# GLU columns and out-projection computed with the tokens in four phases, and put back in order by the engines that read the results

**Profiler page.** How to read it: one execution, slowest core, us unless ns; L and a number is a source line. 1 busy time by engine, 2 the same in 40 slices (tenths; PEclk the granted TensorE clock), 3 DMA queues, 4 the chain that set the end, 5 groups by cost and what they waited for, 6 DMA issues and landing times.

```text
span 3889.7 us, 54962 instructions; the slowest of 8 cores (3837.0 to 3889.7 us)
## 1 busy us (share of the span) xinstructions
PE 3264.2 (84%) x15368; PEld 1452.8 (37%) x15368; DVE 2162.8 (56%) x3594; ACT 2019.8 (52%) x3459; POOL 1024.0 (26%) x786
## 2 busy tenths in 40 slices
PE   1166887888879998998989998989899899989997
PEld 0122333433334343443434343444434343434333
DVE  3024555556556565656566565656666665656563
ACT  0026455454555646555565556565565656465542
POOL 0102323233232322322132323223232323223232
PEclk9977999899989999999999999999999999999787
DMA  9965865568555444433344453434344453433242
GB/s 180 166 155 142 190 164 141 148 157 190 142 159 172 138 160 131 134 111 124 117 145 161 141 171 119 132 110 131 112 164 145 142 169 118 138 111 124 84 136 92
DMA packets 188693, 551.05 MB, mean 142 GB/s; under 512 B 21488, under 2 KB 29168, under 8 KB 182256
## 3 DMA queue, kind: packets, MB, share of 16 engines
q1 hardware_dynamic: 167824, 476.07, 37.6%
q0 software_dynamic: 20576, 71.48, 11.9%
HBM read 549.92 MB, written 69.01 MB: 159 GB/s over the span
## 4 chain that ended last, share of the span: by engine, by line
PE 55%; DVE 14%; DMA 12%; issue 8%; ACT 8%; POOL 1%; SPq 0%; DVEq 0%; ACTq 0%; POOLq 0%
PE PU L528 18%; PE PU L542 12%; PE PM L417 8%; PE PM L382 6%; PE PM L480 5%; DVE ACC L991 4%; DMA YF<-mod_c 4%; DVE YF L1011 3%; ACT VN L669 3%; DVE ACC L994 2%; PE PM L405 2%; PE SM L374 2%; DMA up_b<-WU 2%; DVE YM L822 1%; DMA WU<-up_c 1%
## 5 line engine op out<-in xcount | busy, mean ns | idle before, releaser
L528 PE MATMUL PU<-HTF,WU 128*128 128x512 bf16 x5632 | 1337.4, 397 | 150.1 <-DVE ZT L998 120.0
L528 PEld LDWEIGHTS PU<-HTF,WU 128*128 128x128 bf16 x5632 | 561.0, 101 | 894.9 <-issue 355.8
L1171 POOL TENSOR_TENSOR AT<-ACC 128x512 bf16<-128x512 f32 x352 | 452.2, 1285 | 1400.4 <-ACT ACC L768 1399.8
L991 DVE SCALAR_TENSOR_TENSOR ACC<-PU,PV,ACC 128x511 f32<-128x511 f32 x704 | 525.0, 746 | 429.6 <-ACT ACC L763 420.4
L763 ACT ACTIVATE ACC<-PU,PV 128x512 f32<-128x512 f32 x704 | 536.8, 774 | 409.7 <-PE PU L528 402.4
L542 PE MATMUL PU<-AT,WD 128*128 128x512 bf16 x2816 | 661.8, 394 | 42.0 <-DMA WD<-down_c 39.0
L994 DVE SCALAR_TENSOR_TENSOR ACC<-PU,PV,ACC 128x510 f32<-128x510 f32 x704 | 527.1, 749 | 75.0 <-DVE ACC L991 1.8
L542 PEld LDWEIGHTS PU<-AT,WD 128*128 128x128 bf16 x2816 | 281.1, 100 | 397.6 <-issue 126.6
L382 PE MATMUL PM<-HTM,WA 128*128 128x512 bf16 x1408 | 350.2, 399 | 26.0 <-ACT HTM L603 17.6
L947 DVE SCALAR_TENSOR_TENSOR YM<-YM,DV,SSM 128x512 f32<-128x512 f32 x128 | 183.2, 1500 | 320.2 <-ACT SSM L586 320.2
L417 PE MATMUL PM<-HC,WA 128*128 128x512 bf16 x1488 | 334.8, 383 | 11.3 <-DMA WA<-dg_b 11.3
(11 more groups left out here) (131 smaller groups left out, 2761.3 us busy)
## 6 DMA issues: line engine op xcount, KB each, us to landing
WU<-up_b SPq DMA_DIRECT2D x308, 512.0 KB, 3.3
WD<-down_b SPq DMA_DIRECT2D x224, 352.0 KB, 3.1
WA<-w_in_b SPq DMA_DIRECT2D x154, 256.0 KB, 2.7
WA<-dg_b SPq DMA_DIRECT2D x144, 256.0 KB, 3.0
WA<-w_out_b SPq DMA_DIRECT2D x112, 256.0 KB, 2.6
YF<-mod_c POOLq DMA_DIRECT2D x24, 1024.0 KB, 12.4
WU<-up_c POOLq DMA_DIRECT2D x44, 512.0 KB, 7.8
up_b<-WU SPq DMA_DIRECT2D x44, 512.0 KB, 6.1
```

The lines of the kernel that those rows point to most:

```text
L528: mm = pe.matmul(PU[:, pair, g, :], lhsT=WU[:, i % RU, kc, g * 128:(g + 1) * 128], rhs=HTF[:, kc, :], start=kc == 0, stop=kc == 7)
L991: n = step(v.scalar_tensor_tensor(out=acc[:, g, 1:T], in0=PU[:, pair, g, 0:T - 1], scalar=fw(1, jj), in1=acc[:, g, 1:T], op0=ALU.mult, op1 ...
L1171: g.tensor_tensor(out=AT[:, j - 1, :], in0=acc[:, 0, :], in1=acc[:, 1, :], op=ALU.mult).then_inc(g_at, 1)
```

**Timings so far.**

- time, median of 3: 3855.15 us (3850.18 to 4014.99)
- the profiled execution's own time: 3891.26 us
- its span, slowest core: 3889.7 us (cores 3837.0 to 3889.7)
- PE busy: 3264.2 us, 84%
- DVE busy: 2162.8 us, 56%
- ACT busy: 2019.8 us, 52%
- POOL busy: 1024.0 us, 26%
- mean granted TensorE clock, per core: 0.935 to 0.940
- chain that ended last, by engine: PE 55%, DVE 14%, DMA 12%, issue 8%, ACT 8%

**Reference program.**

```python
h = rms_norm(x, mix_pre_g[l]) * (1.0 + sc1) + sh1
z = h @ w_in[l]                      # 1024 -> 1792
z_a, z_b, z_c = jnp.split(z, [2 * SGU_WIDTH, 2 * SGU_WIDTH + 2 * CONV_WIDTH], axis=-1)
y_a = spatial_gating(jax.nn.gelu(z_a), ...)
y_b = conformer_conv(z_b, ...)       # a, g = split(z_b); h = a * sigmoid(g); causal depthwise conv (31); LayerNorm; silu
y_c = multiscale_pool(z_c, ...)
y = jnp.concatenate([rms_norm(y_a, ga), rms_norm(y_b, gb), rms_norm(y_c, gc)], axis=-1)
y = y @ w_out[l]                     # 1024 -> 1024
x = x + g1 * rms_norm(y, mix_post_g[l])
...
u = causal_depthwise_conv(h @ ffn_up[l], ffn_conv_w[l], ffn_conv_b[l])
ug, uv = jnp.split(u, 2, axis=-1)
y = (jax.nn.gelu(ug) * uv) @ ffn_down[l]
x = x + g2 * rms_norm(y, ffn_post_g[l])
```

**Change tried.** The matmuls of the six GLU blocks and of the eight out-projection blocks read their tokens in the order 0, 4, 8, ..., 508, 1, 5, ..., 509, 2, ..., 3, ... and so write a block whose columns stand in that order, contiguously. The tanh of the gate keeps it. The GLU product, the square and the copy of an out-projection block read PSUM (and TH) contiguously and write to SBUF with a step of four elements, which puts the tokens back in order.

```diff
@@ in_block (TensorE)
-                    mm = pe.matmul(out, lhsT=w[:, kc, :], rhs=HTM[:, kc, :], start=kc == 0, stop=kc == 7)
+                    if p < 6:
+                        mm = pe.matmul(out.rearrange("p (r q) -> p r q", r=4), lhsT=w[:, kc, :], rhs=HTM[:, kc, :].rearrange("p (q r) -> p r q", r=4),
+                                       start=kc == 0, stop=kc == 7)
+                    else:
+                        mm = pe.matmul(out, lhsT=w[:, kc, :], rhs=HTM[:, kc, :], start=kc == 0, stop=kc == 7)
@@ out-projection (TensorE)
-                        mm = pe.matmul(out, lhsT=w[:, kc, :], rhs=YT[:, kc, :], start=kc == 0, stop=kc == 7)
+                        mm = pe.matmul(out.rearrange("p (r q) -> p r q", r=4), lhsT=w[:, kc, :], rhs=YT[:, kc, :].rearrange("p (q r) -> p r q", r=4),
+                                       start=kc == 0, stop=kc == 7)
@@ out-projection (ScalarE)
-                    square_m(k, Q_POST + m, PM[:, b, :])
-                    act.activation(out=YM[:, m, :], in_=PM[:, b, :], func=AF.Copy).then_inc(mb[b], 1)
+                    n = Q_N * k + Q_POST + m
+                    act.wait_ge(p_sqm, n - 3)
+                    act.activation(out=SQM[:, n % 4, :].rearrange("p (q r) -> p r q", r=4), in_=PM[:, b, :].rearrange("p (r q) -> p r q", r=4),
+                                   func=AF.Square).then_inc(a_sqm, 1)
+                    act.activation(out=YM[:, m, :].rearrange("p (q r) -> p r q", r=4), in_=PM[:, b, :].rearrange("p (r q) -> p r q", r=4),
+                                   func=AF.Copy).then_inc(mb[b], 1)
@@ GLU product (VectorE)
-                    v.scalar_tensor_tensor(out=HC[:, c, 30:30 + T], in0=TH[:, (6 * k + c) % 2, :], scalar=1.0, in1=PM[:, ba, :],
+                    v.scalar_tensor_tensor(out=HC[:, c, 30:30 + T].rearrange("p (q r) -> p r q", r=4),
+                                           in0=TH[:, (6 * k + c) % 2, :].rearrange("p (r q) -> p r q", r=4), scalar=1.0,
+                                           in1=PM[:, ba, :].rearrange("p (r q) -> p r q", r=4),
                                            op0=ALU.add, op1=ALU.mult).then_inc(mb[ba], 1)
```

**After the run.** Slower: a run takes 9.0% more time than it did.

The changed kernel takes 4205.66 us (median of 4, 4202.85 to 4390.44) beside 3858.93 us for the kernel before: the ratio is 1.0896, with a 95% interval of 1.085 to 1.0942. It is 347 us slower.

The account below looks back on a forecast made before the run. The prediction took TensorE to bound the kernel where the change acts. It summed 3855 us, 0 for the stepped reads and about 7 us for the writes to 3862 us, with a range of 3842 to 3990 us.

Parts of the forecast that it names:

- The step that failed: GLU-block and out-projection matmuls: two elements in every 16 bytes still feed the array at 216 ns, so 0 us.
- the other side: Same matmuls: the strided read halves the moving stream's rate, about 4180 us; slower by over 2% had chance 0.24.
- the prediction's worse case: Out-projection and GLU-block matmuls: their chain shares double, 194 us plus 127 us, together 321 us, about 4180 us.
- that term: Strided writes of square, copy and GLU product: at most 10 us at stage ends, a few more; about 7 us summed.
- argument of slack: Out-projection: ScalarE works 0.60 + 0.59 us of 1.94 us per block, so its 0.94 us wait absorbs slower writes.

Follow-up runs that it names:

- the kernel with two phases: The changed kernel with reads and writes stepping by two elements instead of four, result in token order: 3883.96 us beside 3853.9 us.
- the kernel with eight phases: The kernel with only the matmul reads stepped, at eight bf16 elements (16 bytes) instead of four, writes contiguous: 5045.3 us beside 3845.11 us.

**Why the prediction was wrong.**

**The main cause.** The stepped reads of the matmuls' moving operand. With a step of four bf16 elements (8 bytes) a 128x128 by 512 matmul takes 451 ns instead of 216 ns, and there are 1792 of them on the engine that bounds the kernel. With the reads alone stepped the kernel took 4193.84 us (ratio 1.0889, 1.0869 to 1.0908); with the full change 4205.66 us (1.0896); with the writes alone stepped 3891.53 us (1.01, 1.0071 to 1.0129).

**The step that failed.** The prediction took it that two elements in every 16 bytes still feed the array at full pace (216 ns a matmul), though no row of the kernel before showed a stepped read, and so it put zero where +235 ns a matmul belonged. It named the other side, reads that halve the rate, with 4180 us, and gave a loss of over 2% a chance of 0.24; the measured 4205.66 us is that case. The forecast of 3862 us and its range up to 3990 us missed.

**What the reads cost, and by what rule.** The time that one matmul of 512 columns takes in a run of them, by how many of its elements share a visit to 16 bytes:

| pattern of the read | elements per visit | visits | one matmul | per visit |
|---|---|---|---|---|
| step one (before) | 8 | 64 | 216 ns | does not bind |
| step two | 4 | 128 | 225 ns | 1.76 ns |
| fours, 32 bytes apart | 4 | 128 | 230 ns | 1.80 ns |
| step four (the change) | 2 | 256 | 451 ns | 1.76 ns |
| pairs, 16 bytes apart | 2 | 256 | 451 ns | 1.76 ns |
| step eight | 1 | 512 | 896 ns | 1.75 ns |

One price, 1.75 to 1.80 ns per visit to another 16 bytes, fits all permuted rows; with step one it would ask for 113 ns (64 x 1.76), less than the 216 ns that the matmul takes in any case. Two ideas that also explain step four were tried and fell: a fetch of two neighbours (pairs would be free, they are not) and a fixed halving for any wide step (step eight would stay at 451 ns). A unit of 16 bytes is what these patterns fit: with 8 bytes step two would cost twice the fours, with 32 bytes step four would cost what the fours do. No run moved the operand's start against it. The Trainium skill, SBUF — State Buffer, Specifications (TRN2), states 16-byte cachelines, at least two hits per line for full bandwidth, and a penalty for each crossing to a new line. By the two hits, step four would cost nothing; the measurement decides and says otherwise: two hits ran at 451 ns, four at 225 ns. The line of 16 bytes and a price for each new line agree with the table.

**The size.** 1792 x 235 ns is 421 us, 26.3 us for each of the 16 stages, and 347 us came out. Both kernels run their matmuls in the same order, so the two traces can be compared piece by piece. In a stage from the middle, the out-projection grew by 15.05 us (14.89 to 29.94) and the last four GLU blocks by 7.53 us (10.36 to 17.89, with two unstepped blocks), all that their 64 and 32 stepped matmuls ask for. The first two GLU blocks took 7.47 us in both. Before, TensorE was busy for only 4.27 us of it: it waited for ScalarE to make the tokens, and then 2.22 us for VectorE to release a PSUM pair of the feed-forward. The 3.8 us more of matmuls filled these waits (7.38 us busy after), so they were free. The rest of the stage took 1.8 us less, a balance of shifts both ways; the granted clock over the stage was 0.97 in both. The stage grew by 20.8 us (217.66 to 238.47), 333 us for sixteen such.

Over the whole of the two traces, counted from each matmul's start to the next one's, the out-projection's 1024 matmuls took 233 us more, the 768 of the GLU blocks 122 us more, and all others 40 us less, which is the 314 us between these two executions (3889.7 and 4204.1 us). The medians lie 347 us apart. Most of the difference is in the end of the traced execution of the kernel before: from its last out-projection on it took 228 us at a granted clock of 0.79, where the kernel with two phases took 201.5 us at 0.94.

The 321 us of the prediction's worse case, which doubled these matmuls' shares of the chain of waits, came near in part by luck: the chain leaves out matmuls that others hide, but the shares were rounded to whole per cents and the matmuls took 2.09 times as long, not twice.

**The writes.** The prediction allowed the stepped writes half as much again, and at most 10 us at the ends of stages and a few us more (7 us in its sum). They doubled: 597 to 1315 ns (square), 591 to 1159 (copy), 688 to 1316 (GLU product). With unstepped matmuls that is 1.31 + 1.17 us of ScalarE for a block that TensorE could give every 1.94 us, so ScalarE paces the out-projection at 2.20 us a block (two in 4.40 us), and the writes alone cost 38 us, 1.0%. So that term too was too small, and its argument of slack failed. In the changed kernel a block takes TensorE 3.8 us and the writes hide behind it: 4205.66 against 4193.84 us, not shown to differ.

**What held.** The prediction took TensorE to bound the kernel wherever the change acts. That held in the out-projection and the last four GLU blocks, and not in the first two, where waits for ScalarE and VectorE took up the slower matmuls. Nothing was removed, so nothing was gained; and the split pattern without a step is free (383 ns against 386).

**What to carry to other kernels.**

A permutation in a matmul's moving operand is free only if each visit to 16 bytes is well used: in bf16 keep a step of at most two, or runs of four, and count about 1.76 ns per visit against the 216 ns of a 512-column matmul. Two phases instead of four, which also put the tokens back in order, took 3883.96 us instead of 4205.66 (one execution). An access that no row of the profile shows is the term to price with a wide range. Slack is to be compared with a doubled write, as stepped writes of ScalarE and VectorE can cost that. And an engine that bounds a stage on the whole can still have waits in some blocks of it, which take up a slower instruction.

**What the runs showed of the hardware.**

The stepped writes do not follow the reads' rule: at step four the f32 copy, one element per 16 bytes, took 1159 ns and the bf16 square, two per 16 bytes, 1315 ns; at step two they took 608 and 746 ns, without a step 591 and 597 ns. Why was not tried.

The pace of the stepped reads did not depend on the granted clock. Two stretches with step-eight matmuls, and the one behind the second of them, of the kernel with eight phases (columns as for the stretches above):

```profile
1720.90:1768.00 47.10, 47.10 (x64) 7.64 (x63) 12.06 (x23) 10.71 (x19) 3.89 (x3) 0.62 0.17 51
1873.30:1935.00 61.70, 61.44 (x73) 9.31 (x74) 0.00 (x0) 10.36 (x19) 0.00 (x0) 0.54 0.14 40
1940.00:1975.00 35.00, 34.07 (x156) 15.29 (x157) 17.65 (x22) 20.93 (x36) 13.66 (x10) 1.00 0.46 137
```

TensorE was busy without a gap, yet the clock granted was 0.54 to 0.62 of full on average, near the lower level of 1.2 GHz; behind the second, with contiguous reads, it was 1.00 from 1940 us on. All 1024 matmuls of the out-projection stayed within 1057 to 1081 ns by their rows, whichever level they met. With step four it did not fall (1.00 in the out-projection of the kernel after, 0.97 over the stage as before). The unstepped matmuls right behind step-eight ones paid for it; first the kernel with eight phases, then the kernel after, at the same place:

```profile
1769.54 4.97 PE L386 MATMUL PM<-HTM,WA 128*128 128x512 bf16 x15 [0.22 <-issue]
```

```profile
1967.60 3.63 PE L386 MATMUL PM<-HTM,WA 128*128 128x512 bf16 x16
```

So here a TensorE that was busy but held up by its reads lost the clock, at no cost to the stepped matmuls but at one to those behind them.
